# Fused score maximum in attention, an early bias split, half a weight part more held, and a recurrent stage in halves

**Trace summary.** One profiled execution on the slowest core, in us unless ns is written; L12 is line 12 of the kernel. 1 busy time (PEld: TensorE's weight loads), 2 busy tenths in 40 slices (PEclk: granted clock), 3 DMA queues, 4 the chain that ended last, 5 costly groups with the idle time before them and its releaser, 6 DMA issues.

```text
span 1904.7 us, 21694 instructions
## 1 busy us (share of the span) xinstructions
PE 1803.5 (95%) x8583; PEld 1033.1 (54%) x8584; DVE 513.6 (27%) x1032; ACT 252.6 (13%) x519; POOL 122.8 (6%) x172
## 2 busy tenths in 40 slices
PE   6989899999999899899999989989999999899998
PEld 3545633333333333233333326867888888788887
DVE  1247532232313222222323313133110006611000
ACT  1125200011001001001001002022110003111000
POOL 3004500000000000100101001000000000200000
PEclk8999999999999999999999999999999999999999
DMA  9558899979999999999999997321344333434430
GB/s 361 178 229 266 320 407 428 428 305 428 428 428 429 428 429 427 428 429 428 429 428 428 428 428 289 133 89 45 133 158 152 133 132 111 176 133 160 150 132 23
DMA packets 93092, 547.38 MB, mean 287 GB/s; under 512 B 5906, under 2 KB 9186, under 8 KB 65298
## 3 DMA queue, kind: packets, MB, share of 16 engines
q1 hardware_dynamic: 92850, 545.75, 71.4%
q10 hardware_dynamic: 192, 0.92, 0.2%
HBM read 545.60 MB, written 1.05 MB: 287 GB/s over the span
## 4 chain that ended last, share of the span: by engine, by line
PE 66%; DMA 27%; DVE 4%; SPq 1%; issue 1%; POOL 1%; ACT 1%; DVEq 0%; POOLq 0%; ACTq 0%
DMA ring<-in_exp_w 26%; PE ps L1182 21%; PE ps L1122 13%; PE ps L1281 12%; PE ps L1153 5%; PE ps L795 4%; PE ps L1076 1%; PE ps L994 1%; PE ps L1094 1%; PE ps L1316 1%; PE ps L1233 1%; DMA ring<-in_w_in 1%; DVE arena L2061 1%; SPq L480 0%; PE ps L750 0%
## 5 line engine op out<-in xcount | busy, mean ns | idle before, releaser
L1122 PE MATMUL ps<-ring,arena 128*64 128x512 f32 x2112 | 470.7, 595 | 45.0 <-DMA ring<-in_exp_w 44.9
L1182 PE MATMUL ps<-hn,ring 128*128 128x272 f32 (+1 forms) x1536 | 346.5, 388 | 0.0
L1122 PEld LDWEIGHTS ps<-ring,arena 128*64 128x64 f32 x2112 | 150.0, 137 | 346.0 <-issue 247.1
L1182 PEld LDWEIGHTS ps<-hn,ring 128*128 128x128 f32 x1536 | 291.8, 190 | 53.3
L1153 PE MATMUL ps<-arena,hn 128*64 128x512 f32 x1056 | 233.9, 595 | 3.5
L1281 PE MATMUL ps<-arena,ring 128*128 128x272 f32 (+1 forms) x1024 | 228.5, 386 | 1.1 <-DVE arena L2011 1.1
L1281 PEld LDWEIGHTS ps<-arena,ring 128*128 128x128 f32 x1024 | 194.3, 190 | 35.0 <-DVE arena L2011 1.9
L1153 PEld LDWEIGHTS ps<-arena,hn 128*64 128x64 f32 x1056 | 75.3, 137 | 140.9 <-issue 140.6
L1912 DVE TENSOR_SCALAR sq<-ps 128x512 f32<-128x512 f32 x33 | 22.8, 692 | 346.9 <-PE ps L1122 346.9
L1824 DVE TENSOR_SCALAR sq<-arena,rstd 128x64 f32<-128x64 f32 x68 | 19.1, 324 | 304.3 <-PE ps L1122 303.6
L1362 ACT ACTIVATE hn<-ps 128x512 f32<-128x512 f32 (+1 forms) x99 | 52.0, 525 | 308.4 <-PE ps L1153 212.2
(11 more groups left out here) (365 smaller groups left out, 1231.1 us busy)
## 6 DMA issues: line engine op xcount, KB each, us to landing
ring<-in_exp_w SPq DMA_DIRECT2D x125, 2048.0 KB, 23.5
arena<-in_exp_w SPq DMA_DIRECT2D x67, 2048.0 KB, 21.6
ring<-in_mlp_w_up SPq DMA_DIRECT2D x16, 2048.0 KB, 7.5
ring<-in_mlp_w_down SPq DMA_DIRECT2D x16, 2048.0 KB, 7.8
ring<-in_ada_w SPq DMA_DIRECT2D x12, 2048.0 KB, 10.5
ring<-in_sb_w_qkv SPq DMA_DIRECT2D x6, 2048.0 KB, 14.0
ring<-in_w_in SPq DMA_DIRECT2D x5, 2048.0 KB, 11.0
ring<-in_lru_w_in SPq DMA_DIRECT2D x4, 2048.0 KB, 7.9
```

The source lines that it names most:

```text
L1122: last = mm(bank(2 + part)[64 * h:64 * h + 64, :], lhs, w[:, k % 2, at:at + 512], start=False, stop=(k == C - 1))
L1182: last = mm(bank((n0 + q) % 8)[:, lo:TT], w[:, k, P * q:P * q + P], act[:, k, lo:TT], start=(k == 0), stop=(k == C - 1))
```

**Timings so far.**

| what | us |
|---|---|
| median of 3 runs | 1906.66 |
| the profiled execution: its time, its span | 1906.46, 1904.7 |
| first modulation product between attention units, to the first product with w_out | 136.2 to 187.8 |
| first w1 product of the first pass | 233.4 |
| passes bound by the stream: from, to | 515, 1142 |
| period of such a pass (a load of 25.51, then 3.68 of TensorE) | 29.4 |
| gate products and inputs of the mixer: from, to the last of the first four inputs | 1604.8, 1623.1 |
| first step of the mixer's output product, the last wait in it | 1641.0, 1646.3 |

**Computes.**

```python
def masked_softmax(s, mask):                      # attention of the first block
    s = jnp.where(mask, s.astype(jnp.float32), NEG)
    p = jax.nn.softmax(s, axis=-1)
    return jnp.where(mask, p, 0.0)
...
def expert_block(args):                           # for each block of tokens of one expert
    e, toks, wts = args
    u = hf[toks] @ w1[e] + b1[e]                  # w1[e]: 1024 x 2048
    g_, lin = u[:, :D_FF], u[:, D_FF:]
    g_ = jnp.minimum(g_, SWIGLU_LIMIT)
    lin = jnp.clip(lin, -SWIGLU_LIMIT, SWIGLU_LIMIT)
    y = ((lin + 1.0) * g_ * jax.nn.sigmoid(SWIGLU_ALPHA * g_)) @ w2[e] + b2[e]
    return y * wts[:, None]
...
def rglru_mixer(x, w_in, conv_w, conv_b, w_rg, b_rg, w_ig, b_ig, lam, w_out):
    gate_in, rec_in = jnp.split(x @ w_in, 2, axis=-1)
    gate = jax.nn.gelu(gate_in)
    u = conv_b + sum(xp[:, j:j + t_len] * conv_w[j] for j in range(CONV_WIDTH))
    r = jax.nn.sigmoid(jnp.einsum('btni,nij->btnj', ub, w_rg).reshape(b, t_len, LRU_WIDTH) + b_rg)
    i = jax.nn.sigmoid(jnp.einsum('btni,nij->btnj', ub, w_ig).reshape(b, t_len, LRU_WIDTH) + b_ig)
    log_a = (-LRU_C * jax.nn.softplus(-lam.astype(jnp.float32))) * r.astype(jnp.float32)
    a = jnp.exp(log_a)
    mult = jnp.sqrt(-jnp.expm1(2.0 * log_a))
    bt = mult * (i * u).astype(jnp.float32)
    _, h = lax.associative_scan(_lru_combine, (a, bt), axis=1)
    return (h.astype(x.dtype) * gate) @ w_out     # 272 tokens; the last 256 leave the kernel
```

**Patch.**

- Attention: the bias addition and the two maxima of a unit become four fused operations that also negate (scores are stored negated, and the exponential has scale -1).
- Bias: b1 and b2 are loaded by SyncE's queue behind the last w_in chunk, and GpSimd splits b1 before the attention units rather than after them.
- Held parts: experts 18, 22 and 26 whole and half a part for expert 30, whose other half is loaded to the ring in its turn.
- Recurrent mixer: decay, input and scan in two halves of four chunks; a squared on ScalarE; gate inputs of 256 tokens rather than 272; the cube of the gelu on ScalarE (square) and VectorE (one fused operation), none of it on GpSimd; the first half of the output product runs over the first four chunks of all four output blocks.

```diff
@@ -82,7 +83,7 @@
 PASS_LOADS = 6


-HELD = (20, 24, 28)
+HELD = ((18, 4096), (22, 4096), (26, 4096), (30, 2048))
 PIECE = 512
 MAX_PASSES = EXPERTS + T * TOP_K // CAP - 1

...
@@ -320,11 +319,19 @@
         self.eye3 = a.take(EXPERTS, dt=BF16)
         self.hot = a.take(CAP, dt=BF16)
         self.index = a.take(EXPERTS)
-        w2_at = ARENA - 864 - 2 * SLOT
-        held_at = w2_at - len(HELD) * SLOT
+        self.seen = a.take(1)
+        bias_at = ARENA - 864 - 2 * D
+        w2_at = bias_at - 2 * SLOT
+        held_at = w2_at - sum(words for _, words in HELD)
         assert a.at <= held_at
-        self.held = Area(arena, held_at).take(len(HELD), SLOT)
-        self.w2 = Area(arena, w2_at).take(2, SLOT)
+        a = Area(arena, held_at)
+        self.held = [a.take(words) for _, words in HELD]
+        self.w2 = a.take(2, SLOT)
+        assert early_all <= bias_at - 2 * FF
+        self.b1 = Area(arena, bias_at - 2 * FF).take(2, FF)
+        a = Area(arena, bias_at)
+        self.b2 = a.take(D)
+        self.b1parts = a.take(2, FF, dt=BF16)


         a = Area(arena)
...
@@ -467,6 +475,11 @@
         if n >= RING:
             wait_for(a_freed(n - RING))
         load(A_AT[n][0], load_of, s.loaded[A_AT[n][0]])
+        if load_of == ("in", 0, 5):
+            for q in range(3):
+                sp.dma_start(m.b1[32 * q:32 * q + 32, :, :],
+                             a["exp_b1"][0].rearrange("e (g n) -> e g n", g=2)).then_inc(s["bias_loaded"], 16)
+            sp.dma_start(m.b2[0:EXPERTS, :], a["exp_b2"][0]).then_inc(s["bias_loaded"], 16)
         if n == 0:
             small_parameters(0)
         elif n == RING - 1:
...
@@ -482,8 +495,18 @@

     def load_held(j):

-        src = a["exp_w1"][0, HELD[j], 0:2 * P, :]
-        sp.dma_start(m.held[:, j, :], src.rearrange("(p k) n -> p (k n)", p=P)).then_inc(s.held_loaded[j], 16)
+        expert, words = HELD[j]
+        src = a["exp_w1"][0, expert, 0:2 * P, :].rearrange("(p k) n -> p (k n)", p=P)
+        sp.dma_start(m.held[j], src[:, 0:words]).then_inc(s.held_loaded, 16)
+
+    def load_rest(j):
+
+        expert, words = HELD[j]
+        r = A_N % RING
+        last = sp.value_load(m.lasts[0:1, expert - 1:expert], min_val=0, max_val=MAX_PASSES - 1)
+        wait_for(pass_freed(last, 0))
+        src = a["exp_w1"][0, expert, 0:2 * P, :].rearrange("(p k) n -> p (k n)", p=P)
+        sp.dma_start(m.ring[:, r, words:SLOT], src[:, words:SLOT]).then_inc(s.rest_loaded, 16)

     def load_part(part, expert):

...
@@ -504,6 +527,7 @@
         if part < 4:
             wait_for(a_freed(A_N + part - RING))
         elif part == 4:
+            sp.wait_ge(s["split_ready"], 1)
             sp.wait_ge(s["wout_done"], C)
         load_part(part, 0)
     sp.wait_ge(s["routed"], 1)
...
@@ -517,12 +541,15 @@
             load_part(part, expert)

     begin = 1
-    for held in HELD + (EXPERTS,):
+    for j, (held, words) in enumerate(HELD):
         with sp.Fori(begin, held) as expert:
             load_expert(expert)
-        if held < EXPERTS:
-            load_expert(held, from_part=1)
+        if words < SLOT:
+            load_rest(j)
+        load_expert(held, from_part=1)
         begin = held + 1
+    with sp.Fori(begin, EXPERTS) as expert:
+        load_expert(expert)

     sp.wait_ge(s["w1_parts"], passes * 4)
     for n, load_of in enumerate(B_LOADS):
...
@@ -577,6 +604,25 @@
     for t in range(2):
         src = m.z[:, t, Z_KC:Z_KS].rearrange("p (g d) -> p g d", g=4).unsqueeze(2).to_broadcast([P, 4, 2, DH])
         g.tensor_copy(m.twice[:, t].rearrange("p g (c d) -> p g c d", c=2), src).then_inc(s["doubled"], 1)
+
+    pool.wait_ge(s["doubled"], 3)
+    link(g.memset(m.b2[EXPERTS:64, :], 0.0))
+    link(g.memset(m.b2[64:P, :], 0.0))
+    link(g.memset(m.b1parts[96:P, :, :], 0.0))
+    pool.wait_ge(s["bias_loaded"], 64)
+    for half in range(2):
+        link(g.tensor_copy(m.b1parts[0:96, half, :], m.b1[0:96, half, :]))
+    for q in (1, 2):
+        for r in range(q, 3):
+            rows = slice(32 * r, 32 * r + 32)
+            for half in range(2):
+                link(g.tensor_tensor(m.b1[rows, half, :], m.b1[rows, half, :], m.b1parts[rows, half, :], ALU.subtract))
+                last = g.tensor_copy(m.b1parts[rows, half, :], m.b1[rows, half, :])
+                if (q, r, half) == (2, 2, 1):
+                    last.then_inc(s["split_ready"], 1)
+                else:
+                    link(last)
+    pool.wait_ge(s["split_ready"], 1)
     for u in range(UNITS):
         if u == 8:
             pool.wait_ge(s["heads_normed"], 5)
...
@@ -613,39 +659,26 @@
                              fill=0.0, base=0, channel_multiplier=1))
     link(g.memset(m.key, -1.0))
     link(g.memset(m.wt, 0.0))
-    link(g.memset(m.wtile, 0.0))
-    link(g.memset(m.b2[EXPERTS:64, :], 0.0))
-    link(g.memset(m.b2[64:P, :], 0.0))
-    g.memset(m.b1parts[96:P, :, :], 0.0).then_inc(s["pool_moe"], 1)
+    link(g.memset(m.seen, 0.0))
+    g.memset(m.wtile, 0.0).then_inc(s["pool_moe"], 1)
     pool.wait_ge(s["pool_moe"], 3)
-
-
-    pool.wait_ge(s["bias_loaded"], 64)
-    link(g.tensor_copy(m.b1parts[0:96, :, :], m.b1[0:96, :, :]))
-    for q in (1, 2):
-        for r in range(q, 3):
-            rows = slice(32 * r, 32 * r + 32)
-            link(g.tensor_tensor(m.b1[rows], m.b1[rows], m.b1parts[rows], ALU.subtract))
-            last = g.tensor_copy(m.b1parts[rows], m.b1[rows])
-            if (q, r) == (2, 2):
-                last.then_inc(s["split_ready"], 1)
-            else:
-                link(last)


     pool.wait_ge(s["split_ready"], 1)
     pool.wait_ge(s["routed"], 1)
     r = A_N % RING
-    for j, expert in enumerate(HELD):
+    for j, (expert, words) in enumerate(HELD):
         last = pool.value_load(m.lasts[0:1, expert - 1:expert], min_val=0, max_val=MAX_PASSES - 1)
         name, value = pass_freed(last, 0)
         pool.wait_ge(s[name], value)
-        seen = m.b1[0:32, 0, 0:1]
+        seen = m.seen[0:32, :]
         link(g.tensor_tensor(seen, seen, seen, ALU.subtract))
-        pool.wait_ge(s.held_loaded[j], 16)
-        for at in range(0, SLOT, PIECE):
-            put = g.tensor_copy(m.ring[:, r, at:at + PIECE], m.held[:, j, at:at + PIECE])
-            if at + PIECE < SLOT:
+        pool.wait_ge(s.held_loaded, 16 * len(HELD))
+        if words < SLOT:
+            pool.wait_ge(s.rest_loaded, 16)
+        for at in range(0, words, PIECE):
+            put = g.tensor_copy(m.ring[:, r, at:at + PIECE], m.held[j][:, at:at + PIECE])
+            if at + PIECE < words:
                 link(put)
         put.then_inc(s.loaded[r], 16)

...
@@ -681,11 +714,6 @@
     for number in range(3):
         sum_squares(number, C)

-    pool.wait_ge(s["chunk_dve"], 52)
-    x, x3 = m.gx[:, 0:4, :], m.g3[:, 0:4, :]
-    link(g.tensor_tensor(x3, x, x, ALU.mult))
-    link(g.tensor_scalar(x3, x3, GELU_A, 1.0, ALU.mult, ALU.add))
-    g.tensor_tensor(x3, x3, x, ALU.mult).then_inc(s["gate_tanh_in"], 1)
     sum_squares(3, C)
     sum_squares(4, C - 1)

...
@@ -922,7 +950,7 @@

     def shift_terms():

-        pe.wait_ge(s["biased"], UNITS)
+        pe.wait_ge(s["maxed"], UNITS)
         pe.wait_ge(s["router_loaded"], 48)
         pe.wait_ge(s["sh_in_ready"], 1)
         mm(bank(1)[:, 0:EXPERTS], m.ones[0:1, :], m.rb[:], start=True, stop=False)
...
@@ -940,7 +968,7 @@
             if u == 0:
                 pe.wait_ge(s["cmp_exp_in"], 1)
             if u >= 2:
-                pe.wait_ge(s["biased"], u - 1)
+                pe.wait_ge(s["maxed"], u - 1)
             score(u)
         if u == 0:
             modulation_half(1, 4)
...
@@ -1332,8 +1360,17 @@
     for n in range(1, C):
         gate_input(n)
     pe.wait_ge(s["r_ready"], 16)
-    for c in range(2):
-        dense(N_LOUT + 4 * c, B_LOUT + c, m.hs, lo=META, made=("lru_y", 0) if c == 0 else None)
+    w = b_slot(B_LOUT)
+    for kh in range(2):
+        for q in range(4):
+            for k in range(4 * kh, 4 * kh + 4):
+                if q == 0:
+                    pe.wait_ge(s["lru_y"], k + 1)
+                last = mm(bank((N_LOUT + q) % 8)[:, META:TT], w[:, k, P * q:P * q + P], m.hs[:, k, META:TT],
+                          start=(k == 0), stop=(k == C - 1))
+            if kh == 1:
+                last.then_inc(s["chunk_done"], 1)
+    dense(N_LOUT + 4, B_LOUT + 1, m.hs, lo=META)

     mlp(1, N_UP1, N_DOWN1, B_UP1, B_DOWN1, 3, 32)

...
@@ -1441,11 +1478,6 @@
             if n >= 2:
                 act.wait_ge(s["o_parts"], n - 1)
             copy(m.PT[:, n % 2, 1, 0:width], bank(5)[:, 0:width], "flipped_act")
-    act.wait_ge(s["o_copied"], 8)
-    for q in range(3):
-        act.dma_start(m.b1[32 * q:32 * q + 32, :, :],
-                      a["exp_b1"][0].rearrange("e (g n) -> e g n", g=2)).then_inc(s["bias_loaded"], 16)
-    act.dma_start(m.b2[0:EXPERTS, :], a["exp_b2"][0]).then_inc(s["bias_loaded"], 16)
     nc.scalar.preload_act_table(ACT.Sqrt)

     def place_tokens(half):
...
@@ -1547,16 +1579,37 @@
```

(166 more changed lines are left out.)

**Effect.** Change in run time: -1.0%.

The changed kernel took 1887.33 us, the median of 4 runs (1886.51 to 1888.67); the kernel before took 1907.43 us beside it (median of 4, 1902.97 to 1910.16). The ratio is 0.9898, with a 95% interval of 0.9877 to 0.9918, so the change makes the kernel 1.0% faster. The profiled execution spans 1885.3 us against 1904.7, which is 19.4 us less.

A forecast was written before the change was run, and what follows sets the result against it. The weight stream bounds the expert passes at 428 GB/s, TensorE and VectorE chains the rest. Attention 2, routing 2.8, held half part 2.4 and recurrent stage 9 sum to 16.2 us: 1890.5 us, range 1885 to 1897.

The forecast's parts named there:

- recurrent stage: Recurrent mixer: with the cube off GpSimd, output product starts near 1636.4 and runs 27.7 us without a gap; 9.5, taken as 9.
- routing: Expert routing: bias split moved off GpSimd's 204 to 225 us gives back 2.4 us at VectorE operations, 0.4 ahead: 2.8 us.
- Attention: Attention units: four fused operations take about 1.4 us instead of 2.05; counts in three or four of twelve units: 2 us.
- Held half part: Expert weight stream: 1.05 MB less in the stretch that the stream bounds, at 428 GB/s: 2.4 us.
- bias bytes are worth nothing: Before the first expert: moving the bias loads gives nothing, as the queues idle just before that expert frees its slot.
- gains ahead of the stream pass on: Attention and routing gains both pass on, as the stream starts anew from TensorE at first expert and the two-pass expert.
- The way to a slower kernel that was priced at 1912 us: Fused operations cost more, second gated half comes late, early split delays first scaling by 10 us: 1912 us; slower has 0.02.

**Why the prediction was right, and which of its terms were mis-sized.**

The forecast was 1890.5 us in a range of 1885 to 1897; the kernel took 1887.3, which is 19.3 us below the 1906.66 that the forecast started from and 20.1 below the kernel before as it ran beside it. The main cause of the gain is the recurrent stage: from the first gate input on TensorE to the end of the output product it takes 63.10 us instead of 72.67, 9.6 of the 19.4 us that the span lost. With only that stage changed the kernel took 1897.05 us against 1907.02, and the stage took the same 63.10 us. The stages that the prediction named are the ones that gained; one term, routing, was too small.

- **Recurrent stage, counted at 9.5 and taken as 9: 9.6 measured.** The forecast was that VectorE's chain from the third of the seven gate inputs (the prediction calls it the third gate product) to the first gated half shrinks to 13.9 us and then ends together with TensorE's gate inputs. It took 13.7 us (1612.45 to 1626.19); the last gate input ended at 1626.23, and the output product began at 1626.33. Put back one by one in the changed kernel, the cube of the gelu on GpSimd costs 4.7 us of the stage (four scans of 7.19 instead of 3.00 us, a wait of TensorE of 3.16 us, and 1.7 us in the matmuls after it), and the old order of the output product 1.8. What is left of the 9.6, 3.1 us if such prices may be added up, was not tried apart. An estimate for the narrower gate inputs, each 3.45 instead of 3.67 us in the chain: eight times 0.22, or 1.8 us.
- **Attention, 2: 2.2 measured.** The four fused operations of the first unit take 1.20 us of the chain, where 1.4 were forecast and the three old ones took 1.99. That counts in few units, since between 161 and 176 us TensorE bounds both kernels. No kernel was run with this change alone; the first product with w_out comes at 185.3 to 186.2 us in four traces with it and at 187.6 and 187.8 in two without.
- **Held half part, 2.4: 2.2 measured.** One load in the chain takes 23.25 us instead of 25.5 at the expert in question, and its pass 27.0 us instead of 29.4. The stretch that the stream bounds takes 625.1 us, not 627.3. This was not run alone either, but the four traces with it have 625.0 to 625.2 us and the two without 627.2 and 627.3.
- **Routing, 2.8: 4.5 measured, and this is the term that was mis-sized.** The delays of VectorE themselves were read rightly: 2.4 us at the two operations, and 0.7 in place of 0.4 ahead of them. The rest, 1.4 us, came behind them, and the sum had no term for it. TensorE had waited 2.90 us for VectorE, and of its next products two filler matmuls took 1.20 us and the gather of eight 3.05 (granted clock 0.64 from 227.4 to 230.5 us), where they now take 0.68 and 1.94. With GpSimd's work put back after the attention, and no bytes with it, the wait (2.06 us) and the slow gather (3.63) came back, and the kernel took 1891.2 us. The same effect was counted for the recurrent stage, since the 27.37 us that 118 matmuls of the old output product took behind its last wait contain it, and forgotten here. The term is not exact: the old routing code was 1.7 us slower in a second trace.
- **That bias bytes are worth nothing, and that gains ahead of the stream pass on:** the first held, since work without bytes brought the loss back. So did the second in these two traces: of 6.72 us at the first expert product, 6.56 are still there where the stream takes over for good. It is not safe, though. From the first expert product to that point five traces have 281.3 to 281.7 us, but the changed kernel with the old order of the output product, which differs only later, has 283.7, with one more wait for the stream at 321.7 us. Whether the extra megabyte loaded ahead plays a part in that is open.
- **1.1 us that no term forecast, and whose cause is open.** They appear in the second block's attention, whose code is the same. From its projections to its first MLP the kernel before takes 166.2 us and the changed one 165.0. The kernel before with the new recurrent stage took 166.5, and of the three other kernels built on the changed one two took 165.0 and the one with the cube on GpSimd 166.4. So the long stretch comes with either code, while the short one was seen with the change only. The difference is in TensorE's clock: 10 us of matmuls there run at a granted clock of 0.71 in the kernel before, 0.83 in the changed one and 0.69 in the one with the cube on GpSimd, and an estimate from 0.71 and 0.83 gives 1.2 us.
- **The way to a slower kernel that was priced at 1912 us** did not come about. The fused operations are the cheaper ones; the second half of the chunks is gated at 1631.0 us, before TensorE is through with the first (at 1633.4, by estimate from 32 matmuls of 0.22 us); and GpSimd's first scaling starts at 142.69 us instead of 143.71, as the split ends 41 us earlier.

The sum by the measured terms is 2.2 + 4.5 - 0.2 + 2.2 + 1.1 + 9.6 = 19.4 us; 16.2 were forecast. Of the 3.2 us between them 1.7 are routing, 1.1 the stretch with the open cause and 0.6 the recurrent stage.

**What to carry to other kernels.**

Read GpSimd's timeline beside every short operation of VectorE that takes long: an operation of 8 columns with 1.26 us is not slow, it is locked out. Moving GpSimd's work to a stretch where TensorE is fully busy cost nothing here: the first modulation product between the attention units starts at 136.12 us, where it was 136.22. When a wait of TensorE of some microseconds is removed, price also the matmuls that follow it, from rows at either clock. And when a producer is done in halves, give its consumer an order that can use the first half for as long as the second one takes.

**What the runs showed of the hardware that was not expected.**

- The lock on a scan with both inputs in SBUF can be followed operation by operation. In the kernel before GpSimd's three operations of the cube end at 1627.79, 1629.27 and 1632.11 us, and the first three scans of VectorE end 0.6 us after each of them, at 1628.37, 1629.84 and 1632.70; the fourth, with GpSimd idle, takes 0.73. Together four scans take 3.00 us alone and 7.19 and 7.48 beside the cube. GpSimd's operations are stretched too: the first of the two products over 1088 columns took 4.11 us and the second 2.76 (2.87 and 2.63 over 1024 columns in the kernel with the cube put back).
- The clock after a wait is no fixed price, even for the same code: behind a wait of 2.90 us the gather of eight matmuls took 3.05 us in the kernel before, and behind a wait of 2.89 us 3.61 in the kernel before with the new recurrent stage. In narrow stretches without a change in them the granted clock is 0.50 or 1.00 (1.2 or 2.4 GHz), here in the kernel with the cube put back, behind the wait of 3.16 us (TensorE's busy time, granted clock, DMA share, GB/s):

```profile
1632.00:1633.00 1.00, 1.00 (x4) 0.50 1.02 399
...
1636.00:1640.00 4.00, 4.00 (x20) 1.00 0.00 0
```

  The Trainium skill, "TensorE: Matmul & The Clock Gate", section "What's actually happening", describes a gate that goes by how busy TensorE has been, with levels of 1.2 and 2.4 GHz. The trace agrees, with these two values; the granted clocks between (0.64, 0.72) are means of stretches that hold both.
